# A depthwise convolution on TensorE: 8 shifts by 2 time phases in place of 4 shifts by 1, with the result regrouped by DMA

## What was changed

A partition of the shifted copies now holds one of 16 channels at one of 8 shifts, and a matmul's 32 output columns are 16 channels times 2 time phases (even and odd tokens), so that it passes 256 columns for 512 tokens. `u` is written split by phase, two blocks side by side, and eight DMAs copy a pair of blocks. A block takes 2 halves of 4 matmuls for each of 4 column groups, 32 as before. ScalarE evicts the two halves of a block into a staging tile (`stg`, two slots in the buffer `xa` of the input), and two DMAs for each pair of blocks regroup it into `U1`, whose rows are channels again, with the phases side by side; squares and casts read `U1`. The second half of the values moves behind the convolution, between it and the queries; sums of pairs follow between its parts. The means need one matmul each instead of two, and later uses of the channels' data reorder the phases through their access patterns. The core of the diff:

```diff
         fsq = qs[:].rearrange("p (k a) t -> p k (a t)", k=2)
         cst = sgr[:].rearrange("p s t -> p (s t)").bitcast(F32)
-        taps = cst[:, 1024:1280].rearrange("p (c k) -> p c k", c=8)
-        delta = cst[:, 1280:1312]
+        taps = cst[:, 1024:1536].rearrange("p (c k q) -> p c k q", c=8, q=2)
+        delta = cst[:, 1536:1552]
+        uh = u[:].rearrange("p k q c n -> p (k q c) n")
+        ur = u[:].rearrange("p k q c n -> p k q (c n)")
+        stg = xa[:].rearrange("p s (r c n) -> p s r c n", r=2, c=2)
+
+        def phases(ap):
+
+            return ap.rearrange("p (n q) -> p q n", q=2)
+
+        def halves(ap):
+            return ap.rearrange("p (q n) -> p q n", q=2)
         W = Weights(n_tiles)
 
         def by_half(ap, k):
...
@@ -408,13 +423,15 @@
             def conv(t, c):
                 b = conv_bank(c)
                 wap = weights(t, U_CONV(c))
-                q.wait_ge(s_u4[c], 64 * (t + 1))
-                open_bank(b, a_cs, nth(t, 8, c))
-                for j in range(8):
-                    for g in range(4):
-                        i = e.matmul(pb[b][32 * g:32 * g + 32, :], lhsT=wap[:, g * 256 + j * 32:g * 256 + j * 32 + 32],
-                                     rhs=u4[:, c, g, 4 * j:4 * j + 512], start=(j == 0), stop=(j == 7),
-                                     tile_position=(0, 32 * g))
+                q.wait_ge(s_u8[c // 2], 128 * (t + 1))
+                open_bank(b, a_cu, nth(t, 8, c))
+                for r in range(2):
+                    for j in range(4):
+                        for g in range(4):
+                            k = (4 * r + g) * 128 + j * 32
+                            i = e.matmul(pb[b][32 * g:32 * g + 32, 256 * r:256 * r + 256], lhsT=wap[:, k:k + 32],
+                                         rhs=u8[:, c // 2, 4 * r + g, 272 * (c % 2) + 4 * j:272 * (c % 2) + 4 * j + 256], start=(j == 0), stop=(j == 3),
+                                         tile_position=(0, 32 * g))
                 i.then_inc(p_cm, 1)
 
             def conv_sums(t, p):
@@ -434,10 +451,8 @@
                 q.wait_ge(g_sel, 5)
                 for k, b, at in ((0, 5, 0), (1, 7, 2)):
                     open_bank(b, d_rs, nth(t, 3, at))
-                    q.wait_ge(a_hi, t + 1)
-                    e.matmul(pb[b][:], lhsT=sel[:, k, :], rhs=HL[:, 0, :], start=True, stop=False)
                     q.wait_ge(d_lo, t + 1)
-                    i = e.matmul(pb[b][:], lhsT=sel[:, k, :], rhs=HL[:, 1, :], start=False, stop=True)
+                    i = e.matmul(pb[b][:], lhsT=sel[:, k, :], rhs=HL[:, 1, :], start=True, stop=True)
                 i.then_inc(p_fs, 1)
 
             def scores(t, s):
...
@@ -545,18 +560,17 @@
                         gate_in(0)
                         gate_z(0)
                 values(t, 0)
+                for c in range(8):
+                    conv(t, c)
                 values(t, 1)
-                for c in range(8):
-                    conv(t, c)
-                    if c in (2, 4, 6):
-                        conv_sums(t, c // 2 - 1)
+                conv_sums(t, 2)
                 for h in range(8):
                     b = conv_bank(h)
                     open_bank(b, d_qk, nth(t, 8, h))
                     project_h(t, U_Q(h) if h < 4 else U_K(h - 4), p_qk, b)
                     if h == 0:
                         conv_sums(t, 3)
-                    if h == 1:
+                    if h == 2:
                         conv_means(t)
                 for i in range(8):
                     b = conv_bank(i)
...
@@ -679,7 +693,7 @@
                 b = next_bank()
                 if i < 8:
                     q.wait_ge(p_cz, nth(t, 8, i))
-                    e.activation(out=aconv[:, i, :], in_=pb[b][:], func=AF.Silu).then_inc(a_cz, 1)
+                    e.activation(out=halves(aconv[:, i, :]), in_=phases(pb[b][:]), func=AF.Silu).then_inc(a_cz, 1)
                 else:
                     q.wait_ge(p_mc, nth(t, 8, i - 8))
                     e.activation(out=yb[:, i - 8, :], in_=pb[b][:], func=AF.Tanh, scale=0.5).then_inc(a_mc, 1)
...
+
+            def conv_evict(t, c):
+                b = conv_bank(c)
+                q.wait_ge(p_cm, nth(t, 8, c))
+                if c >= 4:
+                    q.wait_ge(s_rm[c // 2 - 2], 32 * (t + 1))
+                for r in range(2):
+                    i = e.activation(out=stg[:, c // 2 % 2, r, c % 2, :], in_=pb[b][:, 256 * r:256 * r + 256],
+                                     func=AF.Identity, scale=0.5, bias=pp[:, 40 + 2 * c + r:41 + 2 * c + r])
+                i.then_inc(a_cu, 1)
+
+            def conv_square(t, c):
+                q.wait_ge(s_rm[c // 2], 32 * (t + 1))
+                if c >= 4:
+                    q.wait_ge(p_st, nth(t, 4, c // 2 - 2))
+                elif t > 0:
+                    q.wait_ge(d_on, nth(t - 1, 4, 3))
+                else:
+                    q.wait_ge(d_bc, 8)
+                    q.wait_ge(g_cst, 7)
+                e.activation(out=HP[:, 4 * (c // 2 % 2) + 2 * (c % 2) + 1, :], in_=U1[:, c, :],
+                             func=AF.Square).then_inc(a_cs, 1)
+
+            def v_evict(t, s):
+                q.wait_ge(p_v, nth(t, 8, 4 + s))
+                e.activation(out=vT[:, s, 512:1024], in_=pb[value_bank(4 + s)][:], func=AF.Copy).then_inc(a_v, 1)
 
...
@@ -748,34 +788,27 @@
                 e.activation(out=f4, in_=x4, func=AF.Exp, scale=1.0 / 16.0)
                 e.activation(out=x4, in_=x4, func=AF.Exp, scale=-1.0 / 16.0).then_inc(a_ex, 1)
                 e.activation(out=gar[:], in_=gar[:], func=AF.Exp, scale=-1.0 / 16.0).then_inc(a_ex, 1)
-                for half in range(2):
-                    for s in range(4):
-                        casts(t, U_V(half) + s)
-                        if half == 1 and s % 2 == 1:
-                            q.wait_ge(p_v, nth(t, 8, 4 + s))
-                            e.activation(out=vT[:, s, 512:1024], in_=pb[value_bank(4 + s)][:],
-                                         func=AF.Copy).then_inc(a_v, 1)
+                for s in range(4):
+                    casts(t, U_V(0) + s)
                 for c in range(8):
                     casts(t, U_CONV(c))
-                    q.wait_ge(p_cm, nth(t, 8, c))
-                    if t > 0:
-                        q.wait_ge(s_out[c // 2], 16 * t)
-                    b = conv_bank(c)
-                    e.activation(out=U1[:, c, :], in_=pb[b][:], func=AF.Identity, scale=0.5,
-                                 bias=pp[:, c:c + 1]).then_inc(a_cu, 1)
-                    if c >= 4:
-                        q.wait_ge(p_st, nth(t, 4, c // 2 - 2))
-                    elif t > 0:
-                        q.wait_ge(d_on, nth(t - 1, 4, 3))
-                    else:
-                        q.wait_ge(d_bc, 8)
-                        q.wait_ge(g_cst, 7)
-                    e.activation(out=HP[:, 4 * (c // 2 % 2) + 2 * (c % 2) + 1, :], in_=pb[b][:], func=AF.Square,
-                                 scale=0.5, bias=pp[:, c:c + 1]).then_inc(a_cs, 1)
+                    conv_evict(t, c)
+                casts(t, U_V(1))
+                conv_square(t, 0)
+                conv_square(t, 1)
+                casts(t, U_V(1) + 1)
+                conv_square(t, 2)
+                conv_square(t, 3)
+                v_evict(t, 1)
+                casts(t, U_V(1) + 2)
+                conv_square(t, 4)
+                conv_square(t, 5)
+                casts(t, U_V(1) + 3)
+                conv_square(t, 6)
+                conv_square(t, 7)
+                v_evict(t, 3)
                 q.wait_ge(p_st, nth(t, 4, 3))
-                if t > 0:
-                    q.wait_ge(p_fs, t)
-                e.activation(out=HL[:, 0, :], in_=pb[4][:], func=AF.Copy).then_inc(a_hi, 1)
+                e.activation(out=HL[:, 0, :], in_=pb[4][:], func=AF.Copy, scale=pp[:, 36:37]).then_inc(a_hi, 1)
                 q.wait_ge(d_rs, nth(t, 3, 2))
                 e.activation(out=FP[:, RS, :], in_=FP[:, RS, :], func=AF.Ln, bias=pp[:, 30:31]).then_inc(a_rs, 1)
...
@@ -904,9 +938,9 @@
                 q.wait_ge(g_hs, t + 1)
                 q.wait_ge(g_cst, 3)
                 if t > 0:
-                    q.wait_ge(s_u4[c], 64 * t)
-                e.scalar_tensor_tensor(out=u[:, c, 30:542], in0=FP[:, 8 + c % 2, :], scalar=1.0, in1=pb[b][:],
-                                       op0=ALU.add, op1=ALU.mult).then_inc(d_u, 1)
+                    q.wait_ge(s_u8[c // 2], 128 * t)
+                e.scalar_tensor_tensor(out=u[:, c // 2, :, c % 2, 15:271], in0=phases(FP[:, 8 + c % 2, :]), scalar=1.0,
+                                       in1=phases(pb[b][:]), op0=ALU.add, op1=ALU.mult).then_inc(d_u, 1)
 
             def decay_scan(t, h):
                 q.wait_ge(a_ln, t + 1)
...
@@ -937,19 +971,13 @@
                 q.wait_ge(d_gar, nth(t, 3, 1))
                 e.tensor_copy(out=tail[:].unsqueeze(2), in_=tl[:, :, 3:4]).then_inc(d_gar, 1)
 
-            def values(t):
```

(153 more changed lines are left out.)

## The program it belongs to

```python
h = rms_norm(x, norm_g[l])
proj = h @ w_in[l]
(c_val, c_gate, c_z, q, k, v, g_lr, g_r, m_conv, m_gla) = jnp.split(proj, IN_SPLITS, axis=-1)

u = u_val * jax.nn.sigmoid(u_gate)                       # 1024 channels
u = lax.conv_general_dilated(u, conv_w[:, None, :], window_strides=(1,),
        padding=[(CONV_KERNEL - 1, 0)],                  # 31 taps, causal
        dimension_numbers=('NWC', 'WIO', 'NWC'), feature_group_count=CONV_WIDTH) + conv_b
u = jax.nn.silu(layer_norm(u, ln_g, ln_b))               # mean and variance over the channels
u = u * jax.nn.silu(z)
y_conv = u @ w_proj
...
o = rms_norm(gla_chunked(q, k, v, log_a), gla_norm_g[l])
y_gla = (o * jax.nn.silu(g_r)) @ w_gla_out[l]
y = jax.nn.sigmoid(m_conv) * y_conv + jax.nn.sigmoid(m_gla) * y_gla
out = rms_norm(x + y @ w_out[l], final_g)
```

## Where the time went without the edit

| what | before |
|---|---|
| time, median | 1526.04 us |
| profiled execution, its own time | 1527.3 us |
| span of its slowest core (core 1) | 1525.8 us |
| spans of the 8 cores | 1515.3 to 1525.8 us |
| PE busy | 1437.3 us (94%) |
| VectorE / ScalarE / GpSimd busy | 712.5 / 623.4 / 369.6 us (47 / 41 / 24%) |
| chain that ended last | PE 84%, DMA 10% (the float32 weights 9%) |
| share of the DMA engines' time, hardware queue | 78.7% |
| shift copies `sb_big<-sb_u` | 256 DMAs of 135.0 KB |

### Its profile

One profiled execution on the slowest core, in us unless ns is written; L12 is line 12 of the kernel. 1 busy time (PEld: TensorE's weight loads), 2 busy tenths in 40 slices (PEclk: granted clock), 3 DMA queues, 4 the chain that ended last, 5 costly groups with the idle time before them and its releaser, 6 DMA issues.

```text
span 1525.8 us, 27615 instructions; the slowest of 8 cores (1515.3 to 1525.8 us)
## 1 busy us (share of the span) xinstructions
PE 1437.3 (94%) x8560; PEld 671.1 (44%) x8560; DVE 712.5 (47%) x1103; ACT 623.4 (41%) x1092; POOL 369.6 (24%) x476
## 2 busy tenths in 40 slices
PE   3886876899999999999999999999999999999997
PEld 1343432344544454444544444444544445444543
DVE  2474543535535454435535354455445355353533
ACT  3355542445423453325424453335523354234521
POOL 3003301104231242303331052303222042311423
PEclk9998989899999999999999999999999999999999
DMA  9998999785978669795897859696695959786571
GB/s 269 357 308 252 304 317 325 258 271 154 240 185 295 194 170 282 235 299 153 212 253 233 234 148 265 168 311 179 172 285 188 281 154 223 211 279 204 159 201 56
DMA packets 244285, 354.08 MB, mean 232 GB/s; under 512 B 89008, under 2 KB 121904, under 8 KB 244144
## 3 DMA queue, kind: packets, MB, share of 16 engines
q1 hardware_dynamic: 244144, 352.31, 78.7%
HBM read 257.59 MB, written 41.94 MB: 196 GB/s over the span
## 4 chain that ended last, share of the span: by engine, by line
PE 84%; DMA 10%; SPq 2%; DVE 1%; issue 1%; ACT 1%; POOL 0%; POOLq 0%; DVEq 0%; ACTq 0%
PE ps_pb L346 44%; PE ps_pb L395 14%; DMA sb_wf<-w 9%; PE ps_pb L415 7%; PE ps_pb L528 7%; PE ps_pb L509 6%; PE ps_pb L471 1%; PE ps_pb L480 1%; PE ps_pb L468 1%; DMA sb_U<-x 1%; SPq L1335 1%; PE ps_pb L428 1%; SPq L1296 1%; SPq L1319 0%; PE ps_pb L381 0%
## 5 line engine op out<-in xcount | busy, mean ns | idle before, releaser
L346 PE MATMUL ps_pb<-sb_hT,sb_wn 128*128 128x512 bf16 x2144 | 486.3, 381 | 13.2 <-ACT sb_big L682 4.9
L346 PEld LDWEIGHTS ps_pb<-sb_hT,sb_wn 128*128 128x128 bf16 x2144 | 208.4, 98 | 261.4 <-issue 24.6
L346 PE MATMUL ps_pb<-sb_hT,sb_wf 128*128 128x512 bf16 x928 | 209.6, 379 | 0.0
L1255 POOL TENSOR_TENSOR sb_U<-sb_U,sb_FP 128x512 f32<-128x512 f32 x64 | 93.4, 1488 | 478.6 <-DVE sb_FP L967 478.6
L395 PE MATMUL ps_pb<-sb_wn,sb_hT 128*128 128x512 bf16 x704 | 166.1, 392 | 20.8 <-ACT sb_wn L635 10.6
L346 PEld LDWEIGHTS ps_pb<-sb_hT,sb_wf 128*128 128x128 bf16 x928 | 90.2, 98 | 106.6 <-issue 1.3
L1210 POOL TENSOR_SCALAR sb_Rbf<-sb_Tst,sb_gar 128x256 bf16<-128x256 f32 x128 | 78.4, 629 | 197.1 <-DVE sb_Tst L1014 197.0
L1224 POOL TENSOR_TENSOR sb_yb<-sb_FP 128x512 bf16<-128x512 f32 x64 | 80.8, 1266 | 182.3 <-DVE sb_FP L1046 182.3
L395 PEld LDWEIGHTS ps_pb<-sb_wn,sb_hT 128*128 128x128 bf16 x704 | 69.8, 100 | 110.5 <-issue 34.2
L818 ACT ACTIVATE sb_FP<-ps_pb 128x512 f32<-128x512 f32 x64 | 37.8, 591 | 146.8 <-PE ps_pb L346 146.8
L528 PE MATMUL ps_pb<-sb_wn,sb_yb 128*128 128x512 bf16 x368 | 86.3, 386 | 11.3 <-POOL sb_yb L1224 8.2
(11 more groups left out here) (121 smaller groups left out, 1807.2 us busy)
## 6 DMA issues: line engine op xcount, KB each, us to landing
sb_wn<-w_b SPq DMA_DIRECT2D x442, 256.0 KB, 4.4
sb_wf<-w_b SPq DMA_DIRECT2D x230, 256.0 KB, 4.4
sb_wf<-w SPq DMA_DIRECT2D x88, 512.0 KB, 10.8
sb_big<-sb_u SPq DMA_DIRECT2D x256, 135.0 KB, 4.1
w_b<-sb_wn SPq DMA_DIRECT2D x96, 256.0 KB, 10.9
sb_U<-x SPq DMA_DIRECT2D x34, 512.0 KB, 6.7
out<-sb_U SPq DMA_DIRECT2D x32, 512.0 KB, 8.1
sb_xa<-x SPq DMA_DIRECT2D x30, 512.0 KB, 6.0
```

Source lines behind the costliest of these rows:

```text
L346: i = e.matmul(pb[b][:], lhsT=wap[:, kc * 128:(kc + 1) * 128], rhs=src[:, kc, :], start=(kc == 0), stop=(kc == 7))
L1255: e.tensor_tensor(out=U1[:, c, :], in0=U1[:, c, :], in1=FP[:, MU, :], op=ALU.subtract).then_inc(g_ln, 1)
```

## A guess before measuring

The prediction took never-idle TensorE as the bound in the middle of the run: about 3.5 us net a tile over seven tiles, none for the first, gives 1526 - 25, about 1502 us, range 1474 to 1535.

## On the chip

New time over old: 1.0566, so slower.

The changed kernel took 1614.62 us (median of 4 runs; 1597.65 the lowest) beside 1524.28 us for the kernel before: a ratio of 1.0566, 95% interval 1.0526 to 1.0605. It is slower by about 5.7%. The profiled execution's slowest core took 1606.7 us, 80.9 us more than before.

A forecast was written before the change was run, and what follows sets the result against it.

The forecast's parts named there:

- land in about 3 us: Shift DMAs, read from the kernel before: 0.58 us each to issue on SyncE, landing in about 3 us.
- The saving: TensorE's convolution and means: halved columns and fewer matmuls for the means save 5 to 7.7 us a tile gross.
- forecast 7 to 10 us a tile: Convolution on TensorE: 256 matmuls of 256 columns take 7 to 10 us a tile, in place of 14.7.
- forecast 5 to 7.7: TensorE's gross saving a tile in us, from the convolution and at most 0.8 us from the means.
- issue keeping pairs at 57 ns: Rival in the convolution: issue binds, matmul pairs stay near 57 ns, regroupings wait 4 to 5 us a tile; about 1560 us; slower 0.11.
- The regrouping's round trip: Evicted halves through staging slots and a DMA: first channel sums ready 3 to 4 us later than TensorE asks.
- 3.5 us a tile net gain: Gross saving less the late first channel sums: about 3.5 us a tile, 25 us over seven tiles.

## Review

### Why the prediction was wrong

The forecast was 1502 us, 24 us faster; the change made the kernel 5.7% slower: 1614.62 us (median) beside 1524.28 us. The times of 1545.9, 1563.7 and 1500.1 us below are of the slowest of cores 0 to 3, beside 1526.1 us for the kernel before.

- **The main cause: the shift copies became slow, because each DMA now writes 16 partitions at a step of 8 in place of 32 at a step of 4.** Bytes, packets and DMAs are the same, but a packet of 1080 bytes takes 89.8 ns in place of 50.7, the median landing goes from 4.1 to 9.6 us, and TensorE's convolution waits for copies for 72.6 us in tiles 1 to 7, where it had been busy without a gap. The stage that holds the values and the convolution grew by 80 of the 80.9 us between the two profiled executions. With the copies written to 32 partitions at a step of 4 and all else as changed, packets took 50.0 ns, that wait fell to 3.3 us and the time to 1545.9 us, some 60 us below the 1606.7 us of the changed kernel's profiled execution. With only the new destination put into the kernel before, packets took 90.7 ns and the time rose from 1526.1 to 1563.7 us.
- **It is the spread over partitions that counts; the number of rows or partitions does not explain it.** Thirty-two neighbouring partitions with four rows each were as slow as the change (97.6 ns, 1607.73 us), and issuing the eight unchanged DMAs in alternating order, so that neighbours go to different partitions, gave 75.2 ns and 1566.7 us. The Trainium skill, page "SBUF — State Buffer", section "Door 1: The DMA port swizzle", has a map of partitions to 16 ports on the DMA side: bits 4 to 2 and bit 6 of the partition's number pick the port. By it a step of 4 over 128 partitions reaches all 16, a step of 8 or a block of 32 only 8. The packet times here agree with that: 49.8 to 50.7 ns where it gives 16 ports, 89.8 to 97.6 ns where it gives 8 and neighbouring DMAs mostly write the same half. The traces do not show ports, and no run wrote 16 partitions that the map spreads over all 16, so the ports are the reading that fits every run, not one that was seen directly.
- **The step of the prediction that failed** is that the shift copies "land in about 3 us"; with that the sum puts the convolution's wait for its copies at nothing, though the change moves the convolution ahead of half of the values. The 3 us were read off the old copies, with 4 rows on each of 32 partitions. The diff showed another destination pattern, and no row of the profile before covers that one. Measured were 9.6 us (median) to landing and 72.6 us of waits. The DMA share in that stage was already 0.78 to 0.87; with the slower packets it went to 0.93 to 1.05, and TensorE's convolution also waited 12.8 us for weights, for which it had not waited before.
- **The saving was sized rightly.** A matmul of 256 columns with its weight load took 29 to 30 ns (64 in 1.93 us; 52.3 us for 1792 where the copies were fast), within the forecast 7 to 10 us a tile. With fast copies and no regrouping the stage's busy time was 22.7 us a tile in place of 28.8, so some 6 us saved, within the forecast 5 to 7.7. The route by which it was thought the kernel might end slower, issue keeping pairs at 57 ns, did not happen.
- **The regrouping's round trip was sized too low.** Forecast: sums 3 to 4 us late a tile and 3.5 us a tile net gain (its own terms, 5 to 7.7 less 3 to 4, give 1 to 4.7, with the middle nearer 3). With fast copies the wait for the sums was 32.8 us in 7 tiles, 4.7 us each, and the stage took 29.7 to 33.3 us in tiles 2 to 7, against 28.8 before: no gain was left. So even with fast copies the kernel, at 1545.9 us, was 1.3% above the kernel before. With the regrouping taken out as well it took 1500.1 us. So the round trip costs 45.8 us, about as much as the halved columns are worth (43 us of busy time), and more than its waits alone: beside some 29 us of idle time the stage has 12 us more of busy time, at a granted clock of 0.85 to 0.94 in six of seven tiles in place of 1.00.
- **The clock was left out of the sum.** While TensorE never stops, its granted clock in this stage is 1.00; behind waits of 8.9 and 6.4 us it is at the lower level and 64 matmuls take 3.6 us in place of 1.93. For tiles 1 to 7 of the changed kernel the account is: 94 us idle (281.8 of the stage less 187.7 busy); 29 us for the lower clock, an estimate: 187.7 us busy less the 158.6 us that the same matmuls took with fast copies and no regrouping, at a clock of 1.00; less the 43 us saved (201.6 before less 158.6). That is +80 us. The total comes out by construction; what the rows add is the split.

The new destination alone cost the kernel before 37.6 us, more than its waits on core 1 (15.6 us in tiles 1 to 7). Part of this is the choice of core: the span of core 1 grew by 20.6 us only, from 1525.8 to 1546.4. There the same stage grew by 21.7 us: 15.6 us idle, 10.0 of it value matmuls waiting for weights and 4.0 waits for the copies, and 6 us more of busy time, with a granted clock of 0.95 in three tiles. On core 2, the slowest of 0 to 3 in that execution (1569.0 us, 1515.3 in the kernel before), the stage gives 34 of 54 us; another 18 us are lost before tile 1 begins, and what costs them stays open.

### What to carry to other kernels

Packets of the same size took 1.8 times as long here (89.8 ns in place of 50.7) because of the partitions that their DMA wrote; when a change alters a destination's step, take no landing time from the old pattern, and look at the mean time of a packet first. Where several DMAs each reach only part of the partitions, issue neighbours so that they complement each other: one changed loop order gave back about half of the loss here. And on an engine that never idles, a saving paid for with a long wait can cost twice, in idle time and in the lower clock after it: behind waits of 6.4 and 8.9 us 64 matmuls took 3.6 us here, behind one of 2.0 us still 1.93.

### What the runs showed of the hardware that was not expected

- Slow writers slow their neighbours too: packets of 2048 bytes that started with more than four shift packets in flight took 148 ns (median) in the changed kernel and 86 ns in the kernel before; with none in flight 84 ns in both. With the copies to 32 partitions at a step of 4 they took 84 ns beside shift packets as well.
- Shift packets with the new destination were slow beside a few others already: in the changed kernel those that started with one to six other shift packets in flight took 72 to 82 ns (median), those with fifteen others 94 ns; in the kernel before 48 to 51 ns in each of these cases. The 47 that started with none took 51 ns in the changed kernel, a quarter of them over 70. So they slow each other, which fits a shared port; none had its whole time to itself, so whether a packet alone would be slow stays open.
- Four column groups side by side keep their rate down to 256 columns: 57 ns a matmul at 512 columns, 29 to 30 ns at 256, weight loads included.
